# Spreading the first modulation rows by TensorE, clearing the expert output buffer later, and issuing scores on emptied banks

## The edit

There are three parts. First, the finished modulation rows of the first norm are no longer stored and read back: eight TensorE matmuls, each with a broadcast column of the identity, copy a 512-element piece of a row onto all 128 partitions in PSUM, and ScalarE and VectorE each copy four of them into `rows`. With it, the four groups of loads of x (2, 3, 3 and 2 tiles) each wait for one `mod_w` piece later than before, where there is a later one. Second, GpSimd issues the clearing once TensorE has used 37 of the 40 modulation pieces, behind the bias tables of groups 1 and 2. Third, scores(i) wait until the scores of tile i-1 have been read out of their banks (`s_pre`), not until the probabilities of tile i-1 are normalised (`s_nm`).

```diff
                     for n in range(4):
                         sp.dma_start(W[:, n], src[:, 2 * n:2 * n + 2, 0:UNIT]).then_inc(w_in[n], 16)
-                    sp.wait_ge(s_rows, 1)
-                    unit_rows(sp, acc, 0, 0, s_out, True)
-                    sp.wait_ge(s_out, 64)
...
                     for n in range(len(X_LOADS)):
-                        act.wait_ge(w_in[min(n + 1, 3)], 16)
+                        act.wait_ge(w_in[min(n + 2, 3)], 16)
                         load_x(act, n)
-                    act.wait_ge(s_con, 16)
+                    for v in range(2):
+                        act.wait_ge(s_bc, 2 * v + 1)
+                        for q in range(2):
+                            nc.scalar.activation(rows[:, 2 * v + 1, q * HALF:(q + 1) * HALF], bank(4 * v + q), ACT.Copy)
...
                     m.then_inc(s_mm, 1)
+
+                    pe.wait_ge(s_con, 16)
+                    pe.wait_ge(s_rows, 1)
+                    for v in range(2):
+                        for q in range(4):
+                            part = slice(q * QUART, (q + 1) * QUART)
+                            m = nc.tensor.matmul(bank(4 * v + q), ident[part, q * QUART + v:q * QUART + v + 1].to_broadcast([QUART, P]), acc[part, :], start=True, stop=True)
+                            if q % 2:
+                                m.then_inc(s_bc, 1)
...
+                    for v in range(2):
+                        dve.wait_ge(s_bc, 2 * v + 2)
+                        for q in range(2):
+                            nc.vector.tensor_copy(rows[:, 2 * v, q * HALF:(q + 1) * HALF], bank(4 * v + 2 + q))
...
-                    else:
+                    elif source is not None:
                         for v in range(streams):
                             for n, r in enumerate((A, B)):
                                 sp.dma_start(ab[:, 2 * v + n, :], mods[l, v, r * D:(r + 1) * D].partition_broadcast(P)).then_inc(s_rows, 16)
...
-                            if t == 0:
+                            if t == 0 and source is not None:
                                 dve.wait_ge(s_rows, NROWS)
...
                     nc.gpsimd.memset(zeros, 0.0).then_inc(s_z, 1)
                     pool.wait_ge(s_z, 1)
-                    for n in range(0, rest.shape[1], 16):
-                        m = min(16, rest.shape[1] - n)
-                        pool.dma_start(rest[:, n:n + m, :], zeros.unsqueeze(1).to_broadcast([P, m, HALF])).then_inc(s_cleared, 16)
-
...
                     tables(0, True)
-                    with pool.Fori(1, GROUPS) as g:
+                    for g in range(1, 3):
+                        tables(g, False)
+
+                    pool.wait_ge(s_half, 2 * NPIECE - RING)
+                    for n in range(0, rest.shape[1], 16):
+                        m = min(16, rest.shape[1] - n)
+                        pool.dma_start(rest[:, n:n + m, :], zeros.unsqueeze(1).to_broadcast([P, m, HALF])).then_inc(s_cleared, 16)
+                    with pool.Fori(3, GROUPS) as g:
                         tables(g, False)
...
-                        pe.wait_ge(s_nm, g * 2 * NS + 2 * i)
+                        pe.wait_ge(s_pre, g * 2 * NS + 2 * i)
```

More of the change, by code:

```diff
@@ L204, in modulation @@
                 w_in = [sem(c, f"modw_in{n}") for n in range(4)]
-                s_cz, s_act, s_mm, s_add, s_rows, s_out = (sem(c, n) for n in (
-                    "c_zeroed", "silu_done", "mod_mm", "mod_add", "mod_rows", "mod_out"))
+                s_cz, s_act, s_mm, s_add, s_rows, s_bc = (sem(c, n) for n in (
+                    "c_zeroed", "silu_done", "mod_mm", "mod_add", "mod_rows", "mod_spread"))
                 s_zero, s_idx = sem(c, "zero_set"), sem(c, "idx_cleared")
```

## The computation

```python
def modulate(h, shift, scale): return h * (1 + scale) + shift

c_act, c_ctx_act = silu(c), silu(c_ctx)
for i in range(2):
    mod_l = split(c_act @ mod_w[i] + mod_b[i], 6)       # mod_w: (2, 1024, 6144)
    mod_c = split(c_ctx_act @ mod_w[i] + mod_b[i], 6)
    hl = modulate(rms_norm(xl, norm_mix[i]), mod_l[0], mod_l[1])
    hc = modulate(rms_norm(xc, norm_mix[i]), mod_c[0], mod_c[1])
    # layer 0: per head, scores of a query block with its near keys and all context keys,
    # plus a relative position bias, one softmax, times the values
    p = softmax(concat([q @ k_near.T * scale + bias, q @ k_ctx.T * scale]))
    y = p @ v
    xl = xl + mod_l[2] * (y @ w_o[i]);  ...             # the same for the context
    xl = xl + mod_l[5] * grouped_moe(modulate(rms_norm(xl, norm_ffn[i]), mod_l[3], mod_l[4]))
return rms_norm(xl, final_norm)
```

## The kernel as it stood

| What | Value |
|---|---|
| time, median of 3 runs | 4276.66 us (4273.02 to 4281.04) |
| the profiled execution's own time / its span | 4282.49 us / 4280.8 us |
| 0 to 60 us: TensorE busy, granted clock, DMA share, rate | 13.73 us, 0.73, 0.98, 313 GB/s |
| 130 to 180 us | 33.01 of 50 us, 0.81, 1.04, 403 GB/s |
| 180 to 230 us | 40.03 of 50 us, 0.85, 0.99, 397 GB/s |
| 230 to 280 us | 50.00 of 50 us, 1.00, 0.60, 223 GB/s |
| 330 to 400 us | 66.48 of 70 us, 0.98, 0.56, 205 GB/s |
| 400 to 500 us | 96.90 of 100 us, 0.95, 0.07, 21 GB/s |
| 800 to 900 us | 80.43 of 100 us, 0.98, 0.14, 53 GB/s |
| matmul 128x512 fp32 of a projection (L729), mean | 517 ns |
| the clearing: 7 transfers of 4096 KB and one of 1024 KB, from issue to landing | 47.6 us median; the last 96.9 us |

### Its profile

The page is one execution under the profiler, slowest core; times in us unless marked ns, Lnnn a source line. Parts: engine busy times, 40 slices in busy tenths (PEclk is TensorE's granted clock), DMA queues, the critical chain, the costliest instruction groups (busy, mean ns, idle before and its releaser), DMA issues. The chain is left out here.

```text
span 4280.8 us, 54593 instructions
## 1 busy us (share of the span) xinstructions
PE 3830.7 (89%) x22796; PEld 2936.6 (69%) x22796; DVE 1191.5 (28%) x3087; ACT 776.1 (18%) x1688; POOL 497.1 (12%) x497
## 2 busy tenths in 40 slices
PE   4799999989399999999948999999795899999994
PEld 2556667645377899998725666666543789997873
DVE  3133333322210111111164555555513101011114
ACT  1122333321000000000022333333310000000001
POOL 3100000014200000000061111011023100000003
PEclk7899999999699999999969999999996999999997
DMA  6864001111554467779541000000104555679994
GB/s 180 350 234 155 24 20 28 40 41 44 178 163 133 164 201 243 259 264 308 199 142 31 16 16 16 16 16 11 45 25 145 179 166 193 206 258 308 313 311 164
DMA packets 451177, 621.05 MB, mean 145 GB/s; under 512 B 27552, under 2 KB 346544, under 8 KB 444672
## 3 DMA queue, kind: packets, MB, share of 16 engines
q1 hardware_dynamic: 420952, 516.45, 36.7%
q0 software_dynamic: 22240, 73.58, 4.7%
q10 hardware_dynamic: 7752, 27.59, 1.7%
HBM read 550.54 MB, written 67.40 MB: 144 GB/s over the span
## 5 line engine op out<-in xcount | busy, mean ns | idle before, releaser
L1672 PE MATMUL ps<-item_xT,expert_ring 128*128 128x128 f32 (+9 forms) x8192 | 1168.8, 306 | 1.1 <-DVE item_xT L1749 1.1
L1672 PEld LDWEIGHTS ps<-item_xT,expert_ring 128*128 128x128 f32 x8192 | 1114.9, 191 | 57.2 <-issue 5.7
L1705 PE MATMUL ps<-item_aT,expert_ring 128*128 128x144 f32 (+8 forms) x2304 | 408.7, 333 | 0.0
L1756 DVE TENSOR_TENSOR item_aT<-item_silu,ps 128x128 f32<-128x128 f32 (+9 forms) x256 | 83.7, 327 | 1068.6 <-ACT item_silu L1726 1068.6
L1705 PEld LDWEIGHTS ps<-item_aT,expert_ring 128*128 128x128 f32 x2304 | 359.7, 193 | 24.9 <-issue 1.5
L1726 ACT ACTIVATE item_silu<-ps 128x128 f32<-128x128 f32 (+9 forms) x256 | 79.0, 309 | 1313.6 <-PE ps L1672 1313.6
L729 PE MATMUL ps<-hT,w_group 128*128 128x512 f32 (+1 forms) x704 | 255.9, 517 | 0.4 <-PEq L292 0.4
L374 PE MATMUL ps<-hT,oT 128*128 128x512 f32 x576 | 251.6, 597 | 1.4 <-PEq L979 0.7
L1071 PE MATMUL ps<-hT,w_group 128*128 128x512 f32 (+1 forms) x576 | 232.3, 546 | 0.4 <-PEq L292 0.4
L1622 POOL DMA_INDIRECT gathered<-h_rows,slot_idx x55 | 52.5, 954 | 1523.6 <-PE ps L1655 1513.1
L1767 DVE COPY item_y<-ps 128x512 f32<-128x512 f32 (+3 forms) x106 | 69.0, 684 | 573.5 <-PE ps L1685 396.6
(11 more groups left out here) (206 smaller groups left out, 4086.8 us busy)
## 6 DMA issues: line engine op xcount, KB each, us to landing
expert_ring<-in_expert_w_gate SPq DMA_DIRECT2D x128, 1024.0 KB, 5.3
expert_ring<-in_expert_w_up SPq DMA_DIRECT2D x128, 1024.0 KB, 8.2
expert_ring<-in_expert_w_down SPq DMA_DIRECT2D x64, 2048.0 KB, 9.6
oT<-in_mod_w SPq DMA_DIRECT2D x40, 1024.0 KB, 7.5
slot_out<-rows POOLq DMA_DIRECT2D x7, 4096.0 KB, 47.6
w_group<-in_w_qkv SPq DMA_DIRECT2D x48, 512.0 KB, 3.8
slot_out<-item_y ACTq DMA_DIRECT2D x35, 512.0 KB, 7.5
h_rows<-hr SPq DMA_DIRECT2D x18, 512.0 KB, 2.6
```

Source lines behind the costliest of these rows:

```text
L1672: m = nc.tensor.matmul(gub(j, b, w), ring[:, b // 2, k, w * 256 + (b % 2) * P:w * 256 + (b % 2 + 1) * P], xT[:, k, 0:C], start=k == 0, sto ...
L1705: m = nc.tensor.matmul(yb(j, d), ring[:, 4 + d // 4, f, (d % 4) * P:(d % 4 + 1) * P], aT[:, f, 0:C], start=f == 0, stop=f == FB - 1)
L1756: nc.vector.tensor_tensor(aT[:, b, 0:C], sg[:, b % 2, 0:C], gub(j, b, 1), ALU.mult).then_inc(s_a, 1)
```

## A guess before measuring

Bounds: a serial chain up to 56 us, then engine pace in the norm, mod_w pieces in the first 20 attention steps, later TensorE. Gains 10 + 21 - 3 + 9 = 37 us gave 4240 us, range 4225 to 4256.

## On the chip

Run time went down by 1.2%.

The changed kernel took 4224.51 us (median of 4 runs, 4221.89 to 4226.27), and the kernel before, run beside it, 4278.82 us (4273.02 to 4281.04). The ratio is 0.9875, with a 95% interval of 0.9858 to 0.9892. That is 54 us less where 37 were forecast.

What follows compares the result with a forecast made beforehand.

Steps and rivals of the forecast that it cites:

- The rows of the first norm: Start of the kernel: first scaled tile starts near 46 us in place of 56.05, a gain of 10 us.
- Nothing behind the attention absorbs the gain: Stages after the attention: the summed gain of 37 us reaches the end whole, since stages end in a common wait.
- the early steps: First 20 attention steps: without the clearing, TensorE's waits for mod_w pieces go and its clock holds, gaining 21 us.
- the late ones: Later attention steps: the moved 29 MB fall on the last piece and later group weights, charged at 3 us.
- the net term of 18: Moving the clearing in the attention: 21 us gained in its first 20 steps, less 3 us charged later.
- The late collision: Late modulation pieces in the attention: the moved clearing meets the last piece and later group weights, costing 3 us.
- The scores on emptied banks: Whole attention: the 13.0 us wait for normalised probabilities moves in part to the transposes, leaving a 9 us gain.
- low clock only after the 15 us stall: Early attention: TensorE's lower clock after the long wait for a mod_w piece costs about 3 us more.

## Looking back

### Why the forecast was right in direction and 17 us too small

The main cause of the measured 54 us is that three waits, one behind the other in time, were each shortened, and that the engines had nothing else to wait for there. Each part was also run alone. The rows spread by TensorE, with later loads of x, gave 9.7 us by the medians; the clearing behind the modulation pieces gave 21.2 us; the scores waiting for emptied banks gave 21.8 us. Together that is 52.7 of the 54.3 us. Against the forecast of 37 us, the scores gave 12.8 us more, the clearing 3.2 us more, the rows 0.3 us less, and 1.6 us come only with the parts together.

- **The rows of the first norm.** The forecast took 10 us: 3 from keeping x off the DMA engines while the last weight pieces load, 7 from the read back that goes away, and a stage that ends no earlier, since spreading would take 6 to 8 us. The first tile started 15.5 us earlier (40.54 against 56.05 us). Two terms were mis-sized. The x loads were worth 5.4 us at the finished rows, and with them put back the kernel took 5.2 us more. The spreading took 4.1 us from the end of the rows to the next stage (34.3 to 38.4), because the eight matmuls on 32 partitions each needed 2.00 us together, where 8 x 517 ns of a full projection matmul had been charged (in two other kernels with this part they took 3.60 and 3.66 us). The path through DRAM had needed 8.3 us (39.2 to 47.5). The kernel with this part alone was only 9.7 us faster, so the forecast of 10 met the measured time by luck: the start came 5.5 us earlier than forecast, and about as much was lost again behind the attention, which is the next point.
- **Nothing behind the attention absorbs the gain.** The forecast said so, since stages end in a common wait, and this step failed. From the first gated tile behind the attention to the end, the four profiles without the first part took 3372.8 to 3376.5 us, and the four with it 3377.6 to 3381.5 us, though the instructions are the same. The averages (3374.6 and 3380.0) are 5.4 us apart. Most of that lies at one place in the differential attention, behind a pause of TensorE of 3.6 to 4.2 us. From the transposes ahead of the pause to the next multiplication by the values, the four profiles without the first part took 13.1 to 13.5 us and the four with it 17.2 to 17.6, on average 4.1 us more. The granted clock over 50 us there was 0.97 in the four and 0.90 in the others. In the first profile of the changed kernel, eight projection matmuls behind the pause took 5.94 us where they had taken 3.70. So the first part sets it off, and spreading the rows does so also with the x loads put back. Why the clock comes back later there stays open: the first part also makes the program some 22 to 29 instructions longer in the record, and no run separates that from the earlier start.
- **The clearing.** The forecast took 21 us for the early steps and charged 3 us for the late ones. Alone it gave 21.2 us, so the net term of 18 was 3 us short. The wait of 15.17 us for the first modulation piece went whole. The late collision shows no cost above the scatter: the last piece was waited for 4.51 us, against 2.71 and 0.75 us in two profiles of the kernel before, and from the first to the last addition of pieces the changed kernel took 204.1 and 204.7 us, the kernel before 206.6 and 201.0. The mechanism was told too simply: the forecast spoke of bandwidth alone. With the clearing in flight, which GpSimd also issued ahead of its bias tables, the sync engine issued the first piece at 170.98 us, without it at 146.51 us, and the pieces took 15.2 us to land in the median in place of 6.9. TensorE wanted the first piece at about 171 us; issued at 146.51 it would, by this working, have been there even at 15.2 us of landing, while issued at 170.98 and landing in 6.9 us it would still have been waited for some 7 us. So the late issue was the larger half; no run has one without the other. The Trainium skill, "DMA: Bandwidth & Descriptors", section "Issuing engines are not separate DMA queues", states that transfers started by ScalarE, SyncE or GpSimd run on the same 16 DMA engines and interleave. These landing times agree, and the trace adds that the other queue's issuing instructions got slower too (18.09 against 2.52 us for eight loads of 4 KB).
- **The scores on emptied banks.** This is the step that failed in size: 9 us were forecast for the whole attention, 21.8 us were measured alone, and it makes most of the missing 17 us. The forecast took the 13.0 us of waits ahead of the last scores and supposed that part of them would move to the transposes. Only 1.6 us did (2.6 us of such waits in place of 1.0). The scores (1.36 us a tile) were a link of the softmax chain: TensorE computed them only after VectorE had normalised the tile before, and VectorE then waited for them. With that wait moved to the emptied banks they are done beforehand, and a step of the last group went from 6.26 to 4.91 us. The last group went from 63.8 us, the average of four profiles without this part, to 52.7 us, the average of four with it: 11 us. The five groups before it took 442.3 and 434.7 us on the same averages: 7.6 us, with two waits at three of the boundaries between groups, of about 0.25 and 1.50 to 1.55 us, which are gone with it (the single profiles lie 1.9 to 13 us apart). With the clearing moved too, the first steps took 35.2 us up to the first addition, where they had taken 38.5 us with the clearing moved alone; that is part of what comes only with the parts together.
- **The clock behind a short wait.** The forecast charged low clock only after the 15 us stall. In one profile of the kernel before, waits of 1.50 to 1.55 us at three group boundaries were each followed by scores of 2.50 or 2.51 us at a granted clock of 0.50, the lower of its two levels; in a second profile of the same kernel the scores took 1.36 us behind the same waits, at 1.00. In the changed kernel the waits are gone, and the scores of the same three tiles took 1.36 us. So the change also removed occasions at which the clock could fall. Whether that narrows the spread of the times (13 runs of the kernel before lay between 4269.94 and 4285.62 us, four of the changed one between 4221.89 and 4226.27) isn't settled by so few runs. The Trainium skill, "TensorE: Matmul & The Clock Gate", section "What's actually happening", states that the gate has two states, 1.2 and 2.4 GHz, and is not tied to the kernel's start, so that the moment of a change differs from run to run. The two profiles of one boundary agree with it: 0.50 in one and 1.00 in the other. The place in the differential attention does not show it, as each kernel's two profiles repeat there.

The comparison of two single profiles had suggested 65 us at the end of the attention. Part of that was the first profile of the kernel before, which was slow in the attention: its second profile reached the same tile 15.4 us earlier, at 892.60 us.

### What to carry to other kernels

When a wait for "the result is finished" can be made a wait for "the buffer is empty", price it by what leaves the chain, here one tile of scores per softmax step, and count every stretch in which no filler work covers the chain, not only the longest. Put bulk clearing behind a deadline-bound stream of loads, even when the mean bandwidth would do for both: here it slowed the issue of the other queue (18.09 against 2.52 us for eight small loads) as well as the landing (15.2 against 6.9 us). Before you credit a part of a change with microseconds read between two traces, profile one of the kernels twice.

### What the runs showed of the hardware beyond expectation

- Eight small fp32 matmuls with the data on 32 partitions each, on four different partition groups in turn, took 2.00 us together in two profiles of the changed kernel and 3.60 and 3.66 us in two other kernels; a full 128x512 projection matmul takes 517 ns. What decides between the two is open.
- Issuing on the sync engine's queue was slowed by GpSimd's traffic: six loads of 64 KB took 14.33 us to issue with 29 MB of clearing in flight, and 3.73 us without.
- The same 1.55 us wait of TensorE was followed by a granted clock of 0.50 in one execution and of 1.00 in another, which alone makes about 1.5 us at one boundary (2.50 + 1.45 against 1.36 + 1.09 us for the two groups behind it).
- Stages with identical instructions took 5.4 us longer on average behind a changed first stage, in four profiles against four, with no overlap. 4.1 us of it lie behind one pause of TensorE, where the granted clock came back later; the reason was not found.
